# A Griffin-style decoder layer on one core: the product with w_out made from seven products per unit instead of eight

## The chip, the cores and the metric

The kernel runs on one core of a Trainium2 chip. The metric is the device time of one execution in microseconds (us), and less is better. TensorE (PE) multiplies, ScalarE (ACT), VectorE (DVE) and GpSimd (POOL) do elementwise work, and SyncE (SP) only issues transfers.

## The reference, cut to what matters

```python
y_nsa = nsa_attention(...)                       # 512 tokens
y_fox = fox_attention(...)
merged = (jax.nn.sigmoid(m_a) * (y_nsa @ w_branch_nsa[layer])
         + jax.nn.sigmoid(m_b) * (y_fox @ w_branch_fox[layer]))
x = x + merged @ w_out[layer]                    # 512x2048 times 2048x2048
h = rms_norm(x, ffn_norm_g[layer])
u, v = jnp.split(h @ w_up[layer], 2, axis=-1)    # 2048 x 11264
u = causal_dwconv(u, conv_w[layer], conv_b[layer])
x = x + (jax.nn.gelu(u) * v) @ w_down[layer]
```

## The kernel before

Every fp32 product is made of three matmuls. Each operand is split into a high part (rounded by ScalarE with a copy to fp32r) and a low part (VectorE subtracts the high part from the original), and TensorE adds high times high, high times low and low times high. So each weight tile costs one ScalarE copy and one VectorE subtraction.

The products of the input projection, of w_up and of w_down are already done by a Strassen-Winograd scheme: of a 2x2 block product seven products of sums of blocks are made instead of eight, and the weight sums are made by VectorE, GpSimd or in DRAM. Only the attention merge and the product with w_out are plain.

**The end of the merge** (`merge(S_BB, 1)`). Eight passes of 48 matmuls leave `merged`, transposed (features on the partitions), in the fp32 tile m32, two feature tiles to a pass. After each pass VectorE multiplies by the gates and adds. `merged_hi` and `merged_lo` split each finished quarter of m32 into the tile hl.

**The product with w_out before.** Four groups g of 512 output columns, four weight slots of 1 MB (4 row tiles of w_out) to a group. Here hl is the stationary operand and a row of 512 weights the moving one; the four token tiles accumulate in banks 0 to 3. Weights come through w_raw, w_hi and w_lo, two buffers each. After a group `wo_add` adds x to the banks (x_new), ScalarE sums the squares for the norm, stores x_new to x1_dram, and PE transposes x_new (`x1_transposes`, 16 transposes) into banks 4 to 7, from which ScalarE (`wo_trans`) writes m32 again, one quarter to a group, scaled by the norm's gain. While the last group is multiplied, `h2_hi` and `h2_lo` already split quarters 0 to 2 of the new m32 for the next product.

**The start of the w_up product.** PE first makes two plain blocks from slots `up_v` and `up_u` (k tiles 0 to 15 each, three matmuls to a tile). In between stand the last transposes and a broadcast of the norm's factors (`rs_rep2`), which waits for `rep_ok`: all squares, a square root and reciprocals. Only then `period(1)` of the seven-product scheme starts, one period of 19.9 us for each of 43 units.

GpSimd meanwhile issues `sums_in_dram`, steps of transfers that add blocks of w_down in DRAM: 8 of them beside the product with w_out, 16 beside the w_up product. The order of the instructions on each engine is written out by hand, and semaphores join the engines.

Of the kernel before, what the change touches and what calls it, by code (L numbers as in the profile page):

```python
# [210 lines left out]
def build(nc, x, attn_norm_g, w_in, cmp_pos_k, cmp_w1_k, cmp_w2_k, cmp_pos_v, cmp_w1_v, cmp_w2_v,  # L211
# [181 lines left out]
    def sem(name):  # L393
# [48 lines left out]
    xr_loaded, wo_done, x1_add, x1_sq, x1_put, x1t_ps, x1t_read = (  # L442
        sem(n) for n in ("xr_loaded", "wo_done", "x1_add", "x1_sq", "x1_put", "x1t_ps", "x1t_read"))
# [18 lines left out]
    x_raw_in, X_RAW_BASE = n0_in + n1_in, [n * (21 + b + AFTER_LOADS[b]) for n in (16, 32) for b in range(2)]  # L462
    wo4 = w_out[0].rearrange("(s k p) n -> s p k n", p=P, k=4)
# [341 lines left out]
    def _(pe):  # L805
# [425 lines left out]
        def wo_slot(c, per, i, sub, free):  # L1231
            slot_tokens(slot(c, per, i), 0, 4 * sub, 4, h_hi, h_lo, sub == 0, sub == 3, wo_done, free)

        def x1_transposes(g):
            pe.wait_ge(x1_add, g * 4 + 4)
            for k in range(4):
                pe.wait_ge(x1t_read, g * 4 + (k + 1))
                for t in range(TOK):
                    last = nc.tensor.transpose(pb[4 + k][:, t * P:t * P + P], x1_new[:, t, k * P:k * P + P], ident[:])
                last.then_inc(x1t_ps, 1)  # L1240

        pe.wait_ge(ml_ok, 1)
        wo_slot(S_WO, 0, None, 0, lambda t: (br_read[1], 9 if t < 2 else 10))
        pe.wait_ge(ml_ok, 4)
        with pe.Fori(0, 3) as g:
            for sub in range(1, 4):
                wo_slot(S_WO + sub, 4, g, sub, None)
            wo_slot(S_WO + 4, 4, g, 0, lambda t: (x1_add, g * 4 + (t + 1)))
            x1_transposes(g)
        for sub in range(1, 4):  # L1250
            wo_slot(S_WO + 12 + sub, 0, None, sub, None)
# [17 lines left out]
        pe.wait_ge(x1t_read, 20)  # L1269
# [1593 lines left out]
```

## Time and profile before

| | |
|---|---|
| time, median of 3 | 2674.56 us (2671.62 to 2675.38) |
| the profiled execution | 2674.09 us, span 2672.3 us, mean granted clock 0.996 |
| PE busy | 2635.6 us, 99% of the span |
| DVE, ACT, POOL busy | 2018.1, 1228.3, 497.6 us |
| product with w_out on PE | 1172.5 to 1351.5 us |
| norm's factors ready (`rs_rep`) | 1367.7 us |

The share of an engine says only how long it was busy. What a change is worth is read from the stretch in which it lies: from which engine ends the waits there. In the lists of operations in order of time the first number is the start, the second the duration; pipelined operations of one engine overlap a little, so the distance between two starts is less than the duration.

### The profile page before, as it was taken

What the parts mean: (1) busy time and instruction counts of PE and PEld (TensorE: products, weight loads), DVE (VectorE), ACT (ScalarE), POOL (GpSimd) and SP (SyncE); (2) the same over time, 40 slices, a digit from 0 to 9 for tenths busy, and PEclk for the clock granted to TensorE, in tenths of its full rate; (3) what the DMA queues carried; (4) which work ended last, traced back from release to release, by engine and by line L of the source; (5) the groups of instructions that cost most, each with busy time, mean ns of one, the idle gap of its engine ahead of it and who ended that gap; (6) DMA issues with size and microseconds to landing.
All of it is one profiled execution on the core that took longest, in us unless ns stands there. A gap on an engine that the chain in (4) does not pass through costs nothing.

```text
span 2672.3 us, 39866 instructions
## 1 busy us (share of the span) xinstructions
PE 2635.6 (99%) x14729; PEld 2278.1 (85%) x14729; DVE 2018.1 (76%) x2565; ACT 1228.3 (46%) x1618; POOL 497.6 (19%) x354
## 2 busy tenths in 40 slices
PE   8999999999999999999999999999999999999998
PEld 6899999988888877888888999999999998888886
DVE  5899899875554344542289999999999998888876
ACT  6444444434444244422355555555555544444445
POOL 0144444431443121220001111000000000000002
PEclk9999999999999999999999999999999999999999
DMA  7565665666666589879628888744344446666664
GB/s 224 148 193 177 195 182 176 199 191 180 157 162 182 173 245 257 231 239 242 194 87 215 206 197 203 157 125 122 106 132 115 107 114 236 223 231 223 221 211 150
DMA packets 499163, 489.54 MB, mean 183 GB/s; under 512 B 11589, under 2 KB 376790, under 8 KB 498281
## 3 DMA queue, kind: packets, MB, share of 16 engines
q1 hardware_dynamic: 454855, 367.14, 46.2%
q0 software_dynamic: 36112, 106.36, 16.5%
q10 hardware_dynamic: 8114, 14.95, 1.5%
q8 instruction: 50, 0.82, 0.1%
q14 instruction: 32, 0.26, 0.0%
HBM read 425.46 MB, written 127.96 MB: 207 GB/s over the span
## 4 chain that ended last, share of the span: by engine, by line
PE 91%; DVE 3%; DMA 2%; ACT 2%; issue 1%; POOL 0%; SPq 0%; ACTq 0%; DVEq 0%; POOLq 0%
PE bank L861 23%; PE bank L870 14%; PE bank L1358 14%; PE bank L863 11%; PE bank L811 8%; PE bank L813 8%; PE bank L812 8%; PE bank L1106 2%; PE bank L1100 1%; DMA k_f<-p_dram 1%; DMA w_raw<-in_w_in_dram 1%; DVE ring_lo L2391 0%; DMA w_raw<-in_cmp_w_v_dram 0%; DMA a_in<-a_dram 0%; ACT sq_junk L1408 0%
## 5 line engine op out<-in xcount | busy, mean ns | idle before, releaser
L861 PE MATMUL bank<-hl,ring_hi 128*128 128x512 f32 x1032 | 368.4, 398 | 0.5 <-ACT v_sb L1756 0.5
L1358 PE MATMUL bank<-fold_hi,y_slot 128*128 128x512 f32 x1120 | 345.0, 389 | 0.0
L863 PE MATMUL bank<-hl,ring_lo 128*128 128x256 f32 x1032 | 289.8, 281 | 0.0
L1358 PEld LDWEIGHTS bank<-fold_hi,y_slot 128*128 128x128 f32 x1120 | 210.2, 188 | 43.8
L1852 ACT ACTIVATE fold_hi<-x_raw 128x1024 fp32r<-128x1024 f32 x140 | 148.5, 1062 | 202.0 <-PE bank L1358 199.8
L1944 DVE TENSOR_TENSOR w_lo<-w_raw,w_hi 128x2048 fp32r<-128x2048 f32 x59 | 136.7, 2317 | 137.8 <-ACT w_hi L1376 137.7
L861 PEld LDWEIGHTS bank<-hl,ring_hi 128*128 128x128 f32 x1032 | 194.0, 188 | 46.9 <-ACT v_sb L1756 0.7
L2795 POOL TENSOR_TENSOR v_sb<-v_sb,conv_t 128x512 f32<-128x512 f32 x44 | 68.4, 1554 | 876.0 <-ACT conv_t L1770 862.6
L1732 ACT ACTIVATE ring_hi<-s_a 128x1024 fp32r<-128x1024 f32 x129 | 137.0, 1062 | 202.0 <-PE bank L863 104.5
L1358 PE MATMUL bank<-fold_lo,y_slot 128*128 128x512 f32 x560 | 217.8, 389 | 0.0
L861 PE MATMUL bank<-hl,q_ring_hi 128*128 128x512 f32 x600 | 214.4, 399 | 2.1 <-issue 1.7
L863 PEld LDWEIGHTS bank<-hl,ring_lo 128*128 128x128 f32 x1032 | 195.0, 189 | 0.0
L2570 DVE TENSOR_TENSOR fold_lo<-x_raw,fold_hi 128x1024 fp32r<-128x1024 f32 x140 | 172.1, 1230 | 24.3 <-ACT fold_hi L1852 24.3
L811 PE MATMUL bank<-hl,w_hi 128*128 128x512 f32 x448 | 181.0, 404 | 4.0 <-DVE w_lo L1954 3.8
L1376 ACT ACTIVATE w_hi<-w_raw 128x2048 fp32r<-128x2048 f32 x59 | 113.0, 1916 | 156.5 <-PE bank L813 137.2
L813 PE MATMUL bank<-hl,w_lo 128*128 128x512 f32 x448 | 175.5, 392 | 0.0
L812 PE MATMUL bank<-hl,w_hi 128*128 128x512 f32 x448 | 175.2, 391 | 0.0
L863 PE MATMUL bank<-hl,q_ring_lo 128*128 128x256 f32 x600 | 168.5, 281 | 0.0
L2391 DVE TENSOR_TENSOR ring_lo<-raw,ring_hi 128x1024 fp32r<-128x1024 f32 x129 | 162.9, 1264 | 4.7 <-ACT ring_hi L1732 2.5
L2391 DVE TENSOR_TENSOR ring_lo<-s_a,ring_hi 128x1024 fp32r<-128x1024 f32 x129 | 157.5, 1221 | 5.4 <-ACT ring_hi L1732 5.3
L1440 ACT ACTIVATE q_ring_hi<-q_sum 128x1024 fp32r<-128x1024 f32 x75 | 79.6, 1061 | 162.3 <-DVE q_sum L2049 95.0
L1732 ACT ACTIVATE ring_hi<-raw 128x1024 fp32r<-128x1024 f32 x129 | 136.3, 1057 | 26.0 <-PE bank L870 24.8
(391 smaller groups left out, 7023.8 us busy)
## 6 DMA issues: line engine op xcount, KB each, us to landing
raw<-in_w_up_dram SPq DMA_DIRECT2D x43, 1024.0 KB, 7.2
raw<-in_w_up_dram SPq DMA_DIRECT2D x86, 512.0 KB, 7.6
w_s<-in_w_down_dram POOLq DMA_DIRECT2D x30, 1024.0 KB, 12.6
x_raw<-in_w_down_dram SPq DMA_DIRECT2D x30, 1024.0 KB, 5.1
w_raw<-in_w_in_dram SPq DMA_DIRECT2D x26, 1024.0 KB, 7.6
raw<-in_w_in_dram SPq DMA_DIRECT2D x25, 1024.0 KB, 8.6
raw<-in_w_in_dram SPq DMA_DIRECT2D x50, 512.0 KB, 7.2
x_raw<-w_s SPq DMA_DIRECT2D x20, 1024.0 KB, 5.4
```

Source lines behind the costliest of these rows:

```text
L811: mm(dst, l_hi, r_hi, start=first, stop=False)
L812: mm(dst, l_hi, r_lo, start=False, stop=False)
L813: return mm(dst, l_lo, r_hi, start=False, stop=final)
L861: mm(pb[bank][:], hi[:, w], high_low(y[0][:, k, :], y[1][:, k, :]), start=first and k == 0, stop=False, skip_group_check=True)
L863: last = mm(pb[bank][:, 0:TH], lo[:, w], y[0][:, k, :], start=False, stop=k == KH - 1, skip_group_check=True)
L870: last = mm(pb[bank][:, 0:TH], left[:, w], y[z][:, k, :], start=first and k == 0 and n == 0, stop=k == KH - 1 and n == 2, skip_group_check ...
L1358: last = mm(pb[banks[tt]][:], y[:, z, k, tk], right[:, w], start=first and k == 0 and m == 0, stop=k == 3 and m == 2, skip_group_check=True)
L1732: A(ring_hi[b][:], src, ACT.Copy).then_inc(piece_hi, 1)
L1852: A(fold_hi[k % RING][:], x_raw[b][:, 1024 * h:1024 * h + 1024], ACT.Copy).then_inc(piece_hi, 1)
L1944: V.tensor_tensor(w_lo[:, s.par, :], w_raw[:, s.par, :], w_hi[:, s.par, :].bitcast(F32), ALU.subtract).then_inc(w_ready, 1)
L2391: V.tensor_tensor(ring_lo[b][:], src, ring_hi[b][:].bitcast(F32), ALU.subtract).then_inc(piece_ok, 1)
L2570: V.tensor_tensor(fold_lo[b][:], x_raw[FOLD_AT[p, n] % 4][:, 1024 * h:1024 * h + 1024], fold_hi[b][:].bitcast(F32), ALU.subtract).then_inc ...
```

## The change

Each unit n of 512 output columns is now made of seven products over 256 columns (i, two halves) and 256 tokens (l, two halves), and each product in two halves h of the rows (4 k tiles from each half of the reduction). That makes 56 steps of 24 matmuls whose moving operand has 256 columns. Units 0 to 2 do all seven products of h = 0 and then of h = 1; unit 3 alternates h within each product. The transposed `merged` is combined into T1 to T4 (`wo_t_add`, `wo_t_hi`, `wo_t_lo`), weight sums are made by VectorE (`wo_add1`, `wo_add2`, `wo_add4`) and GpSimd (`wo_add`), the pieces go through a ring of four (`wo_high`, `wo_low`), and eleven additions per unit (`wo_out`) put the seven banks onto x in wo_acc. Since T2 and T4 use the place of m32, the transposed results of units 0 to 2 cannot be put there: each is copied to x1t_out, stored to x1t_dram (12 stores of 256 KB) and loaded back into m32 at the end (3 loads of 1 MB). The eight steps of `sums_in_dram` move into the w_up product.

```diff
+WO_ORDER = ("P1", "P2", "P5", "P6", "P3", "P7", "P4")
+WO_LAST = ("P1", "P5", "P6", "P4", "P7", "P2", "P3")
+WO = [(n, h, p) for n in range(3) for h in range(2) for p in WO_ORDER] + [(3, h, p) for p in WO_LAST for h in range(2)]
...
-        with sp.Fori(0, 4) as i:
-            for s4 in range(4):
-                load(slot(S_WO + s4, 4, i), wo4[s4][:, :, ds(i * 512, 512)], n=512)
...
+        store_x1(2)
+        for k in range(4):
+            store_x1t(2, k)
+        sp.wait_ge(prod_done, wo_product(3, 1, "P5"))
+        load_acc(3)
+        sp.wait_ge(piece_ok, wo_product(3, 0, "P2"))
+        sp.wait_ge(pool_add, wo_pool("add3", 6))
+        sp.wait_ge(s_add, wo_sum("add4", 6))
+        load_cols(slot(S_UP), wup, D_FF)
+        load_cols(slot(S_UP + 1), wup, 0)
+        sp.wait_ge(prod_done, wo_product(3, 1, "P4"))
+        for b in range(2):
+            sp.wait_ge(o_put[b], 16 * 11 + 16 * 6)
+        for k, done in enumerate((g_in[0], g_in[1], q_in)):
+            sp.dma_start(m32[:, 4 * k:4 * k + 4, :], x1t_dram[4 * k:4 * k + 4].rearrange("k p t -> p k t")).then_inc(done, 16)
...
+        def wo_step(n, h, p):
...
+            pe.wait_ge(piece_ok, QKV_PRODUCTS + j + 1)
+            for tt in range(2):
+                tk = slice(tt * P, tt * P + P)
+                dst = pb[bank][:, 256 * tt:256 * tt + 256]
+                for k in range(4):
+                    w = slice(256 * k, 256 * k + 256)
+                    for m, (z, right) in enumerate(((0, q_ring_hi[ring]), (0, q_ring_lo[ring]), (1, q_ring_hi[ring]))):
+                        last = mm(dst, y[z][:, 4 * h + k, tk], right[:, w], start=h == 0 and tt == 0 and k == 0 and m == 0,
+                                  stop=h == 1 and k == 3 and m == 2, skip_group_check=True)
+            last.then_inc(prod_done, 1)
...
+        for j, (n, h, p) in enumerate(WO):
+            wo_step(n, h, p)
+            k = j - 14 * n - 1
+            if n and 0 <= k < 4:
+                pe.wait_ge(acc_add, 11 * n)
+                if 4 * (n - 1) + k:
+                    pe.wait_ge(x1t_read, 4 * (n - 1) + k)
+                x1_transpose(n - 1, k, 7)
+            if (n, h, p) == (3, 0, "P3"):
+                pe.wait_ge(acc_add, acc_count(3, "U10"))
+                pe.wait_ge(x1t_read, 12)
+                x1_transpose(3, 2, 7)
+                x1_transpose(3, 3, 6)
...
+        pe.wait_ge(ml_ok, 6)
+        pe.wait_ge(acc_add, acc_count(3, "P2"))
+        slot_cols(up_v, 0, range(0, 8))
+        pe.wait_ge(acc_add, acc_count(3, "P3"))
+        x1_transpose(3, 0, 5)
+        x1_transpose(3, 1, 2)
         pe.wait_ge(ml_ok, 7)
-        pe.wait_ge(x1_add, 14)
-        slot_cols(up_v, 0, range(0, 8))
-        x1_transposes(3)
...
+            if n == 3 and k == 12:
+                dve.wait_ge(prod_done, wo_product(3, 1, "P2"))
+                lo(slot(S_UP))
+                h2_lo(1)
+                dve.wait_ge(ml_ok, 6)
+                V.tensor_tensor(r11, r12, r11, ALU.subtract).then_inc(t_add, 1)
+        wo_out(3, "P3")
+        h2_lo(2)
+        lo(slot(S_UP + 1))
+        h2_lo(3)
```

The instructions of an engine in their order, with the semaphores that each waits for, show three places. First VectorE, from the gate products of the last merge pass on. Before:

```order
L2307 TENSOR_TENSOR gate_t_94<-bank,gate_t_94 128x512
L2308 TENSOR_TENSOR m_53<-m_53,gate_t_94 128x512 [waits dve_own]
L1944 TENSOR_TENSOR w_lo<-w_raw,w_hi 128x2048 [waits w_hi_done]
L2316 TENSOR_TENSOR hl<-m_53,hl 128x2048 [waits mh_ok]
```

The same place of the changed kernel (q_sum is the weight sum, q_ring_lo the low part of a piece, m32r a low part of T4, m_53 is m32):

```order
L2534 TENSOR_TENSOR gate_t_94<-bank,gate_t_94 128x512
L2535 TENSOR_TENSOR m_53<-m_53,gate_t_94 128x512 [waits dve_own]
L2565 TENSOR_TENSOR m32r<-m_53,m32r 128x4x256 [waits yh_part]
L2621 TENSOR_TENSOR q_sum_146<-raw_121 128x1024 [waits w_used,n1_in0]
L2571 TENSOR_TENSOR q_ring_lo_142<-q_sum_146,q_ring_hi_138 128x1024 [waits piece_hi]
L2625 TENSOR_TENSOR q_sum_146<-q_sum_146,raw_120 128x1024 [waits piece_ok]
L2575 TENSOR_TENSOR hl<-m_53,hl 128x2048 [waits mh_ok]
L2571 TENSOR_TENSOR q_ring_lo_143<-q_sum_146,q_ring_hi_139 128x1024 [waits piece_hi]
L2629 TENSOR_TENSOR q_sum_146<-raw_120,q_sum_146 128x1024 [waits piece_ok]
```

Where one weight subtraction and one split of hl stood, there are now sums and pieces in turn, each sum waiting for the piece before it.

The second place is SyncE's list at the end of the product with w_out. Before, it holds the loads of the first w_up weights:

```order
L704 DMA raw_116<-in_w_up_dram 128x16x128 [waits w_used]
L707 DMA raw_117<-in_w_up_dram 128x8x128 x2
L499 DMA w_raw<-in_w_up_dram 128x16x128 [waits w_ready] x2
```

In the changed kernel these stand behind the last stores and around the reload of m32 (raw_122 and raw_123 are the buffers of unit 1):

```order
L789 DMA x1t_dram<-x1t_out_118 128x512 [waits x1t_read]
L781 DMA x_new<-in_x_dram 128x4x512 [waits prod_done]
L560 DMA w_raw<-in_w_up_dram 128x16x128 [waits w_ready,s_add,piece_ok,pool_add]
L560 DMA w_raw<-in_w_up_dram 128x16x128 [waits w_ready]
L828 DMA m_53<-x1t_dram 128x4x512 [waits o_put1,o_put0,prod_done]
L828 DMA m_53<-x1t_dram 128x4x512 x2
L831 DMA raw_122<-in_w_up_dram 128x16x128 [waits s_add,pool_add,piece_ok]
```

The three loads of 1 MB into m32 are new and stand behind two of w_up; the first of these now waits for a piece.

The third place is VectorE's list from the split of the first new quarter to the reduction of the squares. Before, with three quarters already split when the last additions come:

```order
L2372 TENSOR_TENSOR x_new<-bank,xr 128x512 [waits w_used]
L1944 TENSOR_TENSOR w_lo<-w_raw,w_hi 128x2048 [waits w_hi_done]
L2391 TENSOR_TENSOR ring_lo_122<-raw_116,ring_hi_118 128x1024 [waits piece_hi]
L2396 TENSOR_TENSOR s_a_127<-raw_117 128x1024 [waits n1_in1,x1_sq]
L2386 TENSOR_TENSOR hl<-m_53,hl 128x2048 [waits mh_ok]
L2477 TENSOR_REDUCE st<-st 128x4 [waits x1_sq]
```

In the changed kernel:

```order
L2658 TENSOR_TENSOR hl<-m_53,hl 128x2048 [waits mh_ok]
L2654 TENSOR_TENSOR x_new<-bank,x_new 128x2x256 [waits acc_add,prod_done]
L2157 TENSOR_TENSOR w_lo<-w_raw,w_hi 128x2048 [waits w_hi_done,prod_done]
L2658 TENSOR_TENSOR hl<-m_53,hl 128x2048 [waits mh_ok]
L2699 TENSOR_TENSOR m_53<-m_53 128x8x256 [waits ml_ok]
L2654 TENSOR_TENSOR x_new<-bank,x_new 128x2x256 [waits acc_add,prod_done]
L2658 TENSOR_TENSOR hl<-m_53,hl 128x2048 [waits mh_ok]
L2157 TENSOR_TENSOR w_lo<-w_raw,w_hi 128x2048 [waits w_hi_done]
L2658 TENSOR_TENSOR hl<-m_53,hl 128x2048 [waits mh_ok]
L2707 TENSOR_TENSOR t_155<-m_53,t_155 128x8x256 [waits yh_part]
L2711 TENSOR_TENSOR ring_lo_128<-raw_122,ring_hi_124 128x1024 [waits piece_hi]
L2716 TENSOR_TENSOR s_a_133<-raw_123 128x1024 [waits n1_in1,x1_sq]
```

The reduction of the squares (L2787) is the next row there. All four splits of hl and the first low part of T1 (t_155) now stand ahead of it and behind the last units' additions.

## Rows read from the trace of the kernel before

**Rows 1.** Page, busy time of each engine over the span.

```profile
PE 2635.6 (99%) x14729; PEld 2278.1 (85%) x14729; DVE 2018.1 (76%) x2565; ACT 1228.3 (46%) x1618; POOL 497.6 (19%) x354
```

**Rows 2.** Busy time in the w_out stretch: start:end, length, PE, clock, DMA, GB/s.

```profile
1172.50:1351.50 179.00, 179.00 (x816) 1.00 0.78 214
```

**Rows 3.** Timeline of PE in that stretch, two starts 53 matmuls apart.

```profile
1299.76 0.39 PE L811 MATMUL bank<-w_hi,hl 128*128 128x512 f32 x1
...
1311.77 0.39 PE L813 MATMUL bank<-w_hi,hl 128*128 128x512 f32 x1
```

**Rows 4.** The chain that ended last: transposes, copies, and two narrow products a period apart.

```profile
1317.61 1.75 PE bank L1239 x16
...
1358.81 2.33 ACT m L1706 x4
1361.15 1.93 ACT hl L1727
...
1382.95 1.14 DVE s L2407
...
1600.58 2.87 PE bank L870 x24
...
1620.47 2.88 PE bank L870 x24
```

**Rows 5.** Timeline of DVE: behind the last merge pass; squares' reduction; factors; two 2048-column operations.

```profile
1175.39 2.29 DVE L1944 TENSOR_TENSOR w_lo<-w_raw,w_hi 128x2048 fp32r<-128x2048 f32 x1
...
1365.31 0.18 DVE L2477 TENSOR_REDUCE st<-st 128x4 f32<-128x16 f32 x1
...
1367.04 0.64 DVE L2480 COPY rs_rep<-st 128x128 f32<-128x128 f32 x4
1367.59 2.29 DVE L2484 TENSOR_TENSOR m<-m 128x2048 f32<-128x2048 f32 x1
1369.79 2.29 DVE L2485 TENSOR_TENSOR m<-m 128x2048 f32<-128x2048 f32 x1
```

**Rows 6.** Timeline of ACT: squares, a piece, the copies from the transposes' banks.

```profile
1353.97 0.61 ACT L1697 ACTIVATE sq<-x_new 128x512 f32<-128x512 f32 x1
...
1354.79 0.63 ACT L1697 ACTIVATE sq<-x_new 128x512 f32<-128x512 f32 x1
...
1357.75 1.06 ACT L1732 ACTIVATE ring_hi<-raw 128x1024 fp32r<-128x1024 f32 x1 [0.55 <-ACT sq L1697]
```

**Rows 7.** Costliest groups of the page: a GpSimd operation on 512 columns.

```profile
L2795 POOL TENSOR_TENSOR v_sb<-v_sb,conv_t 128x512 f32<-128x512 f32 x44 | 68.4, 1554 | 876.0 <-ACT conv_t L1770 862.6
```

**Rows 8.** Timeline of GpSimd and of DVE where both work at once.

```profile
1140.59 2.77 POOL L2729 TENSOR_SCALAR nb_late<-nb_late 128x1024 f32<-128x1024 f32 x1 [6.59 <-DMA nb_late<-in_w_down_dram]
...
1140.81 1.36 DVE L2308 TENSOR_TENSOR m<-m,gate_t 128x512 f32<-128x512 f32 x1
```

**Rows 9.** DMA, 1312 to 1352 us and 2215 to 2240 us: rates in 40 slices; issues, us to landing.

```profile
GB/s 225 387 403 268 348 410 371 314 290 290 291 288 290 206 168 314 338 220 9 8 0 0 16 0 182 301 345 218 4 0 0 0 0 0 0 0 0 0 0 0
...
w_raw<-in_w_up_dram SPq DMA_DIRECT2D x2, 1024.0 KB, 5.7
...
GB/s 0 0 62 147 403 403 413 374 301 370 396 347 131 301 144 7 0 0 0 0 0 52 111 292 413 413 410 403 403 390 367 102 88 95 262 354 390 406 396 390
...
xs<-x_dram SPq DMA_DIRECT2D x2, 1024.0 KB, 6.0
```

**Rows 10.** Busy time in short stretches around two gaps of PE (clock behind ACT and POOL).

```profile
562.00:570.00 8.00, 5.57 (x45) 5.25 (x44) 4.70 (x6) 2.66 (x4) 1.24 (x2) 1.00 0.43 148
...
621.00:625.00 4.00, 3.41 (x17) 3.42 (x18) 3.54 (x6) 3.85 (x6) 0.00 (x0) 0.57 0.61 158
```

**Rows 11.** Timeline of PE: the matmul behind the second gap.

```profile
621.59 0.48 PE L811 MATMUL bank<-w_hi,xs_hi 128*66 128x256 f32 x1 [2.63 <-DVE w_lo L1944]
```

**Rows 12.** What PE waited for between 1150 and 1420 us: total, times, longest.

```profile
PE bank L870 <- ACT v_sb L1748: 0.6, 1, 0.6
PE bank L1271 <- DVE rs_rep L2480: 0.3, 1, 0.3
```

More of the change, by code:

```diff
@@ L461, in build @@
     wbr = [w_branch_nsa[0].rearrange("(k p) n -> p k n", p=P), w_branch_fox[0].rearrange("(k p) n -> p k n", p=P)]
-    x_raw_in, X_RAW_BASE = n0_in + n1_in, [n * (21 + b + AFTER_LOADS[b]) for n in (16, 32) for b in range(2)]
-    wo4 = w_out[0].rearrange("(s k p) n -> s p k n", p=P, k=4)
+    x_raw_in, X_RAW_BASE = n0_in + n1_in, [n * (21 + b + done[b]) for n, done in ((16, AFTER_V_LOADS), (32, AFTER_LOADS)) for b in range(2)]
+    wo8 = w_out[0].rearrange("(a h k p) n -> p h a k n", p=P, a=2, h=2)
     wdn = w_down[0].rearrange("(k p) n -> p k n", p=P)
@@ new lines, in store_x1t @@
+        def store_x1t(g, k):
+            sp.wait_ge(x1t_read, 4 * g + k + 1)
+            sp.dma_start(x1t_dram[4 * g + k], x1t_out[k % 2][:]).then_inc(o_put[k % 2], 16)
+        sp.wait_ge(w_ready, S_BB + 6 + 3)
+        load_wo_v(0)
+        sp.wait_ge(w_ready, S_BB + 7 + 3)
+        load_wo_u(0)
+        sp.wait_ge(w_used, S_BB + 7 + 3)
+        load_wo_v(1)
+        load_wo_u(1)
+        load_acc(0)
+        for n in range(3):
+            load_next_v(2 * n)
+            if n:
+                store_x1(n - 1)
+                store_x1t(n - 1, 0)
+                store_x1t(n - 1, 1)
+            load_next_u(2 * n)
+            if n:
+                store_x1t(n - 1, 2)
+                store_x1t(n - 1, 3)
+                sp.wait_ge(x1_put, 16 + 16 * n)
+                sp.wait_ge(x1_sq, 4 * n)
+                load_acc(n)
+            load_next_v(2 * n + 1)
+            load_next_u(2 * n + 1)
@@ L1228, in _ @@
         merge(S_BB, 1)
[L1231 to L1251, printed above, removed]
+        wo_y = {"P1": y11, "P2": y21, "P5": q_t1_, "P6": t2_, "P3": y22, "P7": t3_, "P4": t4_}
@@ new lines, in x1_transpose @@
+        def x1_transpose(g, k, bank):
+            for t in range(TOK):
+                last = nc.tensor.transpose(pb[bank][:, t * P:t * P + P], wo_acc[g // 3][:, t, k * P:k * P + P], ident[:])
+            last.then_inc(x1t_ps, 1)
+        for j, (n, h, p) in enumerate(WO):
[11 more added lines that the diff above has]
+                x1_transpose(3, 3, 6)
@@ L1735, in piece_x @@
             if row == 0:
[L1736 removed]
+                act.wait_ge(n0_in[m.r % 2], m.half * 16 + (16 * AFTER_V_LOADS[m.r % 2] + 16))
             else:
@@ L2374, in _, with wo_add1 @@
-        with dve.Fori(0, 3) as g:
-            for sub in range(1, 4):
-                lo(slot(S_WO + sub + 1, 4, g))
-            wo_add(g, slot(S_WO + 3, 4, g).n)
-            lo(slot(S_WO + 5, 4, g))
-        def y_lo_part(nth, dst, src, high):
-            dve.wait_ge(yh_part, 4 + nth)
-            V.tensor_tensor(dst, src, high.bitcast(F32), ALU.subtract).then_inc(y_part, 1)
+        def wo_add1(s):
+            V.tensor_tensor(wo_sum_of(s), raw[s % 2][1][:, 0, :], raw[s % 2][1][:, 1, :], ALU.add).then_inc(s_add, 1)
```

457 lines of the change are left out of this document (344 added, 113 removed).

## The prediction

> **What bounds the kernel now.** I read the busy shares first: PE 2635.6 of 2672.3 us, no other engine above 76% [rows 1]. Then the w_out stretch: PE is busy for all of its 179.0 us, at full clock [rows 2]. Then the list of PE's waits around it: between 1150 and 1420 us the largest is 0.6 us [rows 12]. So work taken from PE there shortens the span, and every wait put there lengthens it. The other engines are idle half of the stretch, and the question is only whether they deliver in time, since after 1367 us they already run close: the norm's factors came 0.3 us late [rows 12].
>
> **What the matmuls give.** Before there are 4 groups x 16 row tiles x 4 token tiles x 3 = 768 matmuls of 512 columns. Two starts 53 matmuls apart lie 12.01 us apart, 0.2266 us each [rows 3]: 174.1 us. The rest of the stretch are three sets of transposes, 1.75 us each [rows 4], 179.3 together, as measured. Now there are 56 steps x 24 = 1344 matmuls of 256 columns. Their nearest row is a narrow product of the w_up scheme, also 24 matmuls of 256 columns in threes with one tile used twice: 2.87 us [rows 4]. 56 of them are 161.0 us. So **-13.1 us**; the 64 transposes stay the same in number. Below, a matmul could cost half of a wide one (0.1133; 8.7 us less in all); above I see no reason.
>
> The Trainium skill, "TensorE: Matmul & The Clock Gate", section "Wait — 56ns, not 53.3ns?", gives N/2.4 GHz and about 2.5 ns for each matmul. By that, as an estimate, the saving would be 165.7 - 146.7 = 19 us, and the sum below 6 us lower. The rows here have more than that for each matmul, so the trace disagrees.
>
> **The other engines' prices.** VectorE: 1.14 us from start to start for 1024 columns [rows 4], about 1.22 to the result; 2.20 for 2048, 0.7 for 512 [rows 5]. ScalarE: 1.06 for a piece, 0.82 for a square [rows 6], 1.9 for 2048, 0.6 for a copy from a bank [rows 4]. GpSimd 1.55 for 512 [rows 7], so 3.1 for a sum of 1024. A middle unit costs VectorE 14 lows and 4 sums (20.5) and 11 outs (8): 29 of 42 us. It keeps up on average, so only places count where something stands in a queue.
>
> **Start of unit 0** (t = 0 at its first product, 1172.5). VectorE finishes the last gate additions at 2.9 [rows 5]. Then come T4's low part (4.0), the first sum (5.3), ScalarE's high (6.3), the low (7.6). P1 and P2 last until 5.8, so P5 is 1.8 late. Its sum ends at 8.8; meanwhile ScalarE splits the last quarter of m32 and VectorE follows with 2.2 (11.0), then the low of P6 (12.2): wanted at 10.5, 1.7 late. The next sum, a T sum and a low end at 15.6, wanted 15.1; a last one costs 0.3. Together 4.3. GpSimd's first sum runs beside the gate additions; in one such meeting a VectorE operation took 1.36 instead of 0.69 [rows 8], so **+5.0** (2 if VectorE's list moves faster, 7 if GpSimd hits it thrice).
>
> **Bank 7.** The four transposes of a unit now share one bank, so the second waits for ScalarE's copy of the first. ScalarE has before it a piece, a piece that waits for VectorE's low and sum (4.6), four squares (7.9), a piece (8.9) and the copy (9.5), and PE comes at 2 x 2.87 + 0.44 + 2.87 = 9.05. Twice 0.5; in the last unit GpSimd's sum (3.1, behind the last addition of unit 2) goes first and the copy ends at 11.0: 1.9. **+2.9** (0 to 5). The stores behind these copies have over 3 us.
>
> **The end of unit 3** (t = 0 at its start). Its steps on PE end at 44.8 (14 x 2.87, four transposes, 1.9 and 0.9 for two transposes more). SyncE stores the last transposed tile at 19.3, then loads x for unit 3, about 6 us as x1 from DRAM [rows 9], 25 to 26. Only then can VectorE do the five outs (3.4), and behind them stands the low of P2, 30, for which SyncE waits before the two w_up loads. Behind these, in the same list, stand the three reloads of m32. A w_up MB lands after 5.7, and queued ones move at 290 GB/s, 3.6 us; DRAM rows of 2 KB at 410, 2.6 us [rows 9]. So 30 + 5.7 + 3.6 + 3 x 2.6: the quarters of m32 land at 42, 44.5 and 47. ScalarE splits the second (46.4) and the weights (48.2), VectorE the weights (50.5) and the quarter (52.7). PE asks for both at 44.8: **+7.9**. Bounds: 4 if the low of P2 comes at 26 (ScalarE's piece, the earliest), 12 if the reloads go at the w_up rate and x comes 2 us later.
>
> Such a gap also costs clock. Around 564 us PE is idle for 2.43 of 8 us and the clock stays at 1.00; a wait of 2.63 us before 621.59 is followed by 0.57 over 4 us [rows 10, 11], which is 4 x 0.43 = 1.7 us of work less an idle part, so **+1.5** here.
>
> The Trainium skill says on the same page, "HAM oscillation — how this bites in real kernels", that waits on transfers between bursts re-throttle the engine. The second gap's row agrees; it would make the same +1.5 and speaks against this change.
>
> **The norm.** From 52.7 on PE does 24 matmuls (5.4, with the clock's part 7.1) and the last two tiles' transposes (60.7). Then in turn: two copies (61.4), ScalarE's split of the last quarter (63.3), two squares (65.0), the high part of T1 (66.8), VectorE's low part (69.0), piece (70.2), sum (71.3), and the reduction, roots and factors, 2.4 as before [rows 5]: 73.7. PE's cover behind the transposes is 36 matmuls, 8.2 us, to 68.9: **+4.8**, bounds 3 and 6. Before, T1 and the squares were done earlier, and this gap was 0.3, which is taken off. Behind the factors the lists are the same in both kernels. A clock fall after this second gap delays PE, but PE had a wait of 0.6 behind it [rows 12]; I take +0.4 (0 to 1.5).
>
> The 8 `sums_in_dram` move to periods of the w_up product that had none. A period is 19.9 us [rows 4] and 24 of 44 are used; hidden. If not, the first product from w_s waits, at over 400 us' distance.
>
> **Sum**: -13.1 + 5.0 + 2.9 + 7.9 + 1.5 + 4.8 - 0.3 + 0.4 = +9.1. Against the profiled execution (2674.09 us, as the median within 0.5) that is **2683 us**.
>
> **The rivals.**
> 1. *Forecast*: the reload and the norm stand open at the end, 2683; its own range 2679 to 2689. 0.58.
> 2. *The reload comes in time* (not slower). If the second quarter is in SBUF by about 36, the 7.9 and the 1.5 vanish and the factors still come 4.8 late: about 2674. For it: DMA is idle in parts of that stretch before [rows 9], and in before four loads fit there. Against it: SyncE's list has the P2 wait ahead of all five. 0.20.
> 3. *The lists run ahead and only matmuls count* (faster). VectorE and ScalarE have a third of their time free; if they are early by 3 us wherever I let a queue wait, only the norm's 4.8 stays: -13.1 + 4.8 - 0.3 = -8.6, 2665. Against it: at the start and in bank 7 the chains are made of dependent rows. It decides where P5 of unit 0 starts within 0.5 us of P2's end. 0.10.
> 4. *The reload is much later*. If x for unit 3 or the w_up loads land as late as 15 us, because the stores of x1 and of the tiles stand in the same queue, the gap grows by 9: 2692. 0.12.
>
> **How the numbers follow.** A change of 0.2% (5.3 us) is about what a measurement tells. Faster than 2669: rival 3, 0.10. Same: rival 2 and the low edge of the forecast, 0.22. Slower than 2679.9: 0.68. The range leaves out half of rival 3's side and a part of 4's: 2669 to 2692.
>
> **What would show it.** In the changed profile PE should have narrow steps of 2.87 us without gaps in units 1 and 2, waits of 1.8 and 1.7 us at P5 and P6 of unit 0, a wait of some 8 us before `up_v` whose releaser is VectorE's low part (L2658) with DMA into m_53 before it in the chain, the clock at about half behind it, and a wait of some 5 us for rs_rep. Periods from unit 1 on should take 19.9 us as before. Wrong would be: steps that take longer than 2.87 (then the moving of weights of 256 columns costs more), or the reload landed by 36.

## The result, and the profile after

The changed kernel takes 2707.9 us (2707.5 to 2711.5, 4 runs), beside 2673.7 us for the kernel before: a ratio of 1.0128, 95% interval 1.0116 to 1.0140, or 34 us slower. The prediction said slower, by 9. The profiled execution has a span of 2706.0 us and a mean granted clock of 0.989. The page's busy times, to be read against [rows 1]:

```profile
PE 2637.1 (97%) x15305; PEld 2307.0 (85%) x15305; DVE 2125.5 (79%) x2666; ACT 1264.2 (47%) x1670; POOL 535.4 (20%) x369
```

PE's busy time did not fall, though there is less to multiply. Busy time by stretch (units 0, 1, 2, 3, and the rest up to `period(1)` at 1411.7; columns: window, length, PE, PEld, DVE, ACT, POOL busy, clock, DMA share, GB/s):

```profile
1171.80:1224.50 52.70, 44.25 (x338) 43.17 (x337) 48.73 (x37) 21.53 (x21) 13.70 (x5) 0.94 0.40 132
1224.50:1272.90 48.40, 43.94 (x355) 43.56 (x354) 37.20 (x34) 20.19 (x27) 9.92 (x4) 0.96 0.49 161
1272.90:1320.20 47.30, 43.89 (x354) 43.51 (x353) 34.18 (x31) 20.30 (x27) 7.48 (x3) 0.96 0.46 156
1320.20:1369.00 48.80, 44.67 (x362) 44.42 (x360) 28.33 (x28) 18.66 (x25) 7.18 (x3) 0.97 0.49 160
1369.00:1411.70 42.70, 28.30 (x115) 23.04 (x114) 32.83 (x29) 23.08 (x25) 0.00 (x0) 0.80 0.49 139
```

Where before there was one row with PE busy for all of its 179.0 us at clock 1.00 [rows 2], no unit is free of idle time now and none has the full clock. What PE waited for between 1150 and 1450 us (total, times, longest), which answers to [rows 12]:

```profile
PE bank L939 <- DVE hl L2658: 9.4, 1, 9.4
PE bank L1383 <- DVE q_ring_lo L2571: 8.5, 6, 3.5
PE bank L1389 <- ACT x1t_out L1891: 6.6, 3, 4.1
PE bank L1389 <- DVE wo_acc L2654: 5.4, 2, 4.0
PE bank L1427 <- DVE rs_rep L2790: 5.0, 1, 5.0
```

Together 34.9 us. L1383 is `wo_step`, L1389 the transposes, L939 the first w_up block (`up_v`), L1427 the broadcast of the norm's factors. VectorE (its low parts, its additions and the norm's factors) is the releaser of 28 of the 35. A step that waits for nothing takes what was forecast; PE's timeline at the start of one step and of the next:

```profile
1258.47 0.28 PE L1383 MATMUL bank<-q_ring_hi,q_t 128*128 128x256 f32 x1
...
1261.35 0.28 PE L1383 MATMUL bank<-q_ring_hi,m32r 128*128 128x256 f32 x1
```

2.88 us for 24 matmuls. So the matmuls were priced rightly, and the loss lies in waits and in the clock. The chain of work around the reload shows the mechanism forecast for it (start, duration, what):

```profile
1354.94 4.70 PE bank L1383 x39
1359.73 10.36 DMA m<-x1t_dram
1370.16 1.77 issue
1371.93 1.90 ACT w_hi L1532
1373.93 2.29 DVE w_lo L2157
1376.22 2.21 DVE hl L2658
1378.48 0.80 PE bank L939
1379.28 0.43 PE bank L940
...
1382.02 0.23 PE bank L941
```

The reload of m32 lands at 1370.1, ScalarE and VectorE split, and the first matmuls behind the gap take 0.43 us instead of 0.23: half of the granted clock, 1.2 GHz instead of 2.4.

One thing the prediction had priced too low shows in VectorE's timeline and, below it, in that of GpSimd:

```profile
1212.56 1.22 DVE L2565 TENSOR_TENSOR m32r<-m,m32r 128x1024 fp32r<-128x1024 f32 x1
1213.69 2.89 DVE L2654 TENSOR_TENSOR wo_acc<-wo_p,wo_acc 128x512 f32<-128x512 f32 x1
...
1217.64 0.68 DVE L2654 TENSOR_TENSOR wo_acc<-bank,wo_acc 128x512 f32<-128x512 f32 x1
1218.24 4.26 DVE L2571 TENSOR_TENSOR q_ring_lo<-raw,q_ring_hi 128x1024 fp32r<-128x1024 f32 x2
```

```profile
1212.79 3.25 POOL L3106 TENSOR_TENSOR q_sum<-raw 128x1024 f32<-128x1024 f32 x1 [16.39 <-DVE q_ring_lo L2571]
1217.89 2.40 POOL L3116 TENSOR_TENSOR s<-raw,raw 128x1024 f32<-128x1024 f32 x1 [1.86 <-DVE q_ring_lo L2571]
```

An addition that takes 0.69 us alone takes 2.89 beside a GpSimd sum, and two low parts 4.26 instead of 2.35. The addition ends 0.55 us after GpSimd's sum (1216.59 and 1216.04), the first of the low parts 1.08 us after it (1221.37 and 1220.29): both as if they had run only when GpSimd was done. GpSimd makes 15 such sums (L3106, L3116) in this product.

### The profile page after: what moved, and what is told of

It reads as the page before. It is cut to its first block, busy times and chain, and to the rows that moved or that the text cites. A ratio compares the mean times of both kernels' runs of the same rounds, so it can differ in the third digit from the quotient of the medians.

```text
span 2706.0 us, 41194 instructions
## 1 busy us (share of the span) xinstructions
PE 2637.1 (97%) x15305; PEld 2307.0 (85%) x15305; DVE 2125.5 (79%) x2666; ACT 1264.2 (47%) x1670; POOL 535.4 (20%) x369
## 3 DMA queue, kind: packets, MB, share of 16 engines
q1 hardware_dynamic: 470839, 381.82, 47.4%
## 4 chain that ended last, share of the span: by engine, by line
PE 87%; DVE 6%; ACT 3%; DMA 2%; issue 2%; POOL 0%; SPq 0%; ACTq 0%; DVEq 0%; POOLq 0%
PE bank L989 22%; PE bank L998 14%; PE bank L1514 14%; PE bank L991 11%; PE bank L939 6%; PE bank L941 6%; PE bank L940 6%; PE bank L1383 2%; PE bank L1234 2%; DVE q_ring_lo L2571 1%; PE bank L1228 1%; DMA k_f<-p_dram 1%; DMA w_raw<-in_w_in_dram 1%; DVE wo_acc L2654 0%; ACT q_ring_hi L1830 0%
## 5 line engine op out<-in xcount | busy, mean ns | idle before, releaser
L1514 PEld LDWEIGHTS bank<-fold_hi,y_slot 128*128 128x128 f32 x1120 | 210.3, 188 | 43.7
L939 PE MATMUL bank<-hl,w_hi 128*128 128x512 f32 x448 | 182.6, 408 | 12.6 <-DVE hl L2658 9.4
L2912 DVE SCALAR_TENSOR_TENSOR x<-bank,st,x 128x512 f32<-128x512 f32 x140 | 104.7, 748 | 42.2 <-PE bank L1514 42.0
L989 PEld LDWEIGHTS bank<-hl,q_ring_hi 128*128 128x128 f32 x600 | 112.8, 188 | 29.2 <-issue 1.7
## 6 DMA issues: line engine op xcount, KB each, us to landing
w_s<-in_w_down_dram POOLq DMA_DIRECT2D x30, 1024.0 KB, 12.4
```

The source lines that it names most:

```text
L939: mm(dst, l_hi, r_hi, start=first, stop=False)
L989: mm(pb[bank][:], hi[:, w], high_low(y[0][:, k, :], y[1][:, k, :]), start=first and k == 0, stop=False, skip_group_check=True)
L1514: last = mm(pb[banks[tt]][:], y[:, z, k, tk], right[:, w], start=first and k == 0 and m == 0, stop=k == 3 and m == 2, skip_group_check=True)
L2912: V.scalar_tensor_tensor(d, pb[fold_banks(p, n)[tt]][:], rr[:, m:m + 1], d, ALU.mult, ALU.add).then_inc(fold_add, 1)
```

## The experiments

All kernels are compared by their medians and by **the stretch** in the profiled execution from the first matmul of the product with w_out to the first of `period(1)`: 1172.5 to 1376.9 before, 204.4 us; 1171.8 to 1411.7 after, 239.8 us. It leaves out what varies ahead of it. Behind it, the kernel before takes another 1295.4 us and the changed one 1294.3.

A stretch is read from one execution, and unit 2 alone varies by 1.5 us in it: it takes 47.4 us in the changed kernel and 47.3 in "norm early", but 45.9 in "reload first", "reload split" and "clock cover", which are the same as the changed kernel up to there. PE waits about 1.4 and 2.0 us in unit 2 in all five. Behind the second wait the granted clock falls in the first two and not in the other three. The windows of the step behind it, in the changed kernel and then in "reload split":

```profile
1286.19:1290.92 4.73, 4.73 (x30) 4.73 (x29) 3.40 (x2) 1.11 (x3) 2.38 (x1) 0.66 0.50 192
```

```profile
1282.56:1287.30 4.74, 4.74 (x43) 4.74 (x42) 3.95 (x3) 2.52 (x4) 2.41 (x1) 1.00 0.52 199
```

In the same 4.7 us PE has 30 matmuls in the one and 43 in the other. So where an edit lies behind unit 2, its gain is read from the part behind unit 3, which takes 42.7 us in the changed kernel.

| kernel | median us | ratio to before (95%) | stretch us |
|---|---|---|---|
| changed | 2707.9 | 1.0128 (1.0116 to 1.0140) | 239.8 |
| GpSimd sums with one input | 2696.9 | 1.0092 (1.0075 to 1.0108) | 231.4 |
| all sums on VectorE | 2699.8 | 1.0097 (1.0080 to 1.0114) | 232.9 |
| reload first | 2700.8 | 1.0102 (1.0085 to 1.0119) | 232.6 |
| squares spread | 2702.2 | 1.0110 (1.0093 to 1.0127) | 233.9 |
| norm early | 2701.2 | 1.0109 (1.0093 to 1.0124) | 233.0 |
| clock cover | 2707.7 | 1.0129 (1.0113 to 1.0144) | 241.2 |
| reload split | 2697.6 | 1.0095 (1.0079 to 1.0110) | 228.3 |
| spread lists | 2702.8 | 1.0107 (1.0091 to 1.0122) | 235.7 |
| spread lists, norm, reload | 2688.6 | 1.0056 (1.0042 to 1.0069) | 220.2 |
| the same, sums reordered | 2673.8 | 1.0004 (0.9995 to 1.0013) | 203.4 |
| the same, P7's sums on GpSimd | 2677.4 | 1.0013 (1.0003 to 1.0022) | 206.2 |
| first sum early | 2674.2 | 1.0004 (0.9995 to 1.0013) | 203.7 |

The theory at the start (A): GpSimd's two-input sums hold VectorE up, its lists come late, and the waits are long enough to halve the clock. The rival (B): the order in the lists does it, and GpSimd is beside the point.

**GpSimd's sums with one input.**

```diff
-                G.tensor_tensor(wo_sum_of(s), r[1][:, 0, :], r[1][:, 1, :], ALU.add).then_inc(pool_add, 1)
+                G.tensor_scalar(wo_sum_of(s), r[1][:, 0, :], 1.0, None, ALU.mult).then_inc(pool_add, 1)
```

and the same at the sum for P7; the second summand of 15 sums is left out.

> The changed kernel, with GpSimd's 15 weight sums made from one operand each (a copy of the first summand of the same size, so the second summand of these sums is left out). Theory A: GpSimd's two-input sums (2.4 us each) hold VectorE's two-input operations up to their whole length, the lists come late, and the waits are long enough to halve the clock. Then the VectorE operations of 2.3 to 4.3 us beside GpSimd's sums shrink to at most 1.9, and unit 0 falls from 52.4 to about 46, units 1 to 3 from 48 to about 45: 10 to 15 us less, some 2695. Rival B: the lists' own order does it (unit ends with eleven outs, four squares before the copies), GpSimd is beside the point: within 3 us of 2708.

The stretch shrinks by 8.5 us, 6.2 of them in unit 0. The same two places of VectorE's timeline:

```profile
1205.94 1.52 DVE L2654 TENSOR_TENSOR wo_acc<-wo_p,wo_acc 128x512 f32<-128x512 f32 x1
...
1209.13 2.91 DVE L2571 TENSOR_TENSOR q_ring_lo<-raw,q_ring_hi 128x1024 fp32r<-128x1024 f32 x2
```

GpSimd's operations take longer than before (2.77 us and more), and still they hold VectorE up by 0.83 and 0.56 us instead of 2.20 and 1.91. So theory A is right as far as it goes. It does not go as far as expected: in units 1 and 3 the waits for the last addition (3.3) and for x1t_out (4.5) stay. These belong to B.

**All sums on VectorE.** The 15 sums move into VectorE's list, each directly behind the piece that frees its buffer:

```diff
+                if x in ("P3", "P7") and m < 3:
+                    if (x, 2 * m + g) != ("P7", 6):
+                        wo_pool_sum({"P3": "add1", "P7": "add3"}[x], 2 * m + g + 1)
```

> All of the changed kernel's weight sums are made by VectorE, GpSimd makes none. VectorE gets 15 x 1.14 us more of its own work, about 4 us to a unit, and no more blocks. Theory A: a block costs about 2.1 us each, more than the sum itself, so this is faster by 3 to 10 us (2698 to 2705). Rival B (VectorE's lists are late because of what stands in them): the lists get longer, and the time goes up by 3 to 8 us.

The stretch is 7.0 us shorter, though VectorE has 17 us more work of its own.

**Squares one by one.**

```diff
-            if n and k == 1:
-                act.wait_ge(acc_add, 11 * n)
-                for tt in range(TOK):
-                    square(n - 1, tt)
             if n and 2 <= k < 6:
                 x1t_high(n - 1, k - 2, k - 2)
+                if k == 2:
+                    act.wait_ge(acc_add, 11 * n)
+                square(n - 1, k - 2)
```

> ScalarE's four squares of a unit, until now in one block ahead of the first copy from bank 7, stand one by one behind the four copies. Rival B: the waits of units 1 to 3 for x1t_out (2.0, 4.1, 0.5 us) and the half clock behind them are due to this block (3.3 us): 5 to 9 us less, about 2701. Theory A: the copies wait for pieces that GpSimd and VectorE hold up, the squares stand where ScalarE is idle: less than 3 us.

5.9 us less in the stretch, 3.7 of them in unit 2, where the wait of 2.00 us for x1t_out and the slow step behind it are gone. The slow step, 1.5 us, is also missing in kernels that don't change anything there, so 2.2 us of the 3.7 are sure. B holds too: a part of the loss is the order in ScalarE's list.

**Reload first**, then **reload split.** In SyncE's list the three reloads move ahead of the two w_up loads; in the second kernel two of them do, the third goes between the w_up loads, and in VectorE's list T1's first sum moves behind the last addition. The second kernel's edit in SyncE's list:

```diff
+        reload(0, g_in[0])
+        reload(1, g_in[1])
         sp.wait_ge(piece_ok, wo_product(3, 0, "P2"))
...
         load_cols(slot(S_UP), wup, D_FF)
+        reload(2, q_in)
         load_cols(slot(S_UP + 1), wup, 0)
```

> SyncE's list alone: the three reloads of m32 stand ahead of the wait for the low of P2 and of the two w_up loads. If the first step of the prediction on the end of unit 3 is right (the place in the queue is what costs), the wait of 9.4 us for L2658 and the slow matmuls behind it (1.4) go, and what comes next is the w_up weights' split, at most 2 us late: about 2699. The norm's wait stays at 5 us. If the reload is late because of the stores ahead of it or because of VectorE's list, less than 3 us is won.

> The changed kernel with SyncE's list as in the run with all changes: two reloads of m32, the first w_up weights, the third reload, the second weights; T1's first sum behind the last addition. The run with all reloads first kept a wait of 3.5 us for L2658, with ScalarE's copy of the w_up weights late ahead of it. If that landing was what remained, the wait is below 1 us now and the kernel takes 10 to 12 us less than the changed one: 2697. If the wait stays at 3.5, the split of hl on VectorE is what ends it.

With the reloads first, the wait for L2658 falls from 9.4 to 3.5 us and the stretch by 7.2, of which 6.0 lie behind unit 3. The chain names what is left:

```profile
1344.97 17.90 PE bank L1383 x149
1362.86 0.64 issue
1363.50 1.92 ACT w_hi L1532
...
1365.51 2.29 DVE w_lo L2157
1367.81 2.21 DVE hl L2658
```

ScalarE's copy of the w_up weights starts only at 1363.5, and VectorE has hl's split behind theirs. In the split list the wait is 0.8 us. The stretch is 11.6 us shorter than in the changed kernel, of which 10.3 lie behind unit 3 (32.4 us instead of 42.7), and the medians differ by 10.3. So the order of the transfers is the cause: SyncE's list alone gives 6.0 us, its split form with T1's sum out of the way nearly all. What T1's sum has of the last 4.3 us was not tried by itself.

**Norm early.** The last squares, the reduction and the factors directly behind the last addition:

```diff
         h2_lo(2)
+        dve.wait_ge(x1_sq, 16)
+        link(V.tensor_reduce(mx[:, 0:4], ss.rearrange("p (g t) -> p t g", t=TOK), AX.X, ALU.add))
+        rstd(mx[:, 0:4], nmx[:, 0:4], nmx[:, 4:8], nmx[:, 8:12], rr[:, 0:4], 2)
...
         lo(slot(S_UP + 1))
```

> Of the changed kernel only the lists of VectorE and ScalarE behind the last product change: the last two squares, the reduction, the root and the factors stand directly behind the last addition (P3) and the split of the third quarter, ahead of the weights' split and of T1. Theory (the norm is late because four lists stand ahead of it): the wait of 5.05 us for rs_rep and the slow matmuls behind it (2.4 us, of which 1.1 was absorbed) go: about 6 us less, 2702. Rival: what is moved behind it (T1's parts, the first pieces of unit 1) is late instead, and period(1) waits: within 2 us of 2708.

As forecast: 6.9 us less in the stretch. The wait for rs_rep is gone, one of 1.0 us for w_lo stands in its place, and about 1 us comes back behind `period(1)` (v_sb, 1.3 and 0.8 us instead of 0.5 and 0.6).

**Clock cover.** Transposes of the identity fill the two late waits; they produce nothing:

```diff
+        pe.wait_ge(acc_add, acc_count(3, "P2"))
+        cover(96)
         pe.wait_ge(ml_ok, 6)
...
+        cover(48)
         pe.wait_ge(rep_ok, 3)
```

> The changed kernel with idle work for TensorE in its two late waits: 96 transposes of the identity (8.6 us by the 0.09 us that one takes in the trace) into the free bank 3 ahead of the wait for the reload, and 48 (4.3 us) ahead of the wait for rs_rep. They produce nothing and only fill the waits of 9.35 and 5.05 us. Theory: the half clock behind a wait comes from the idleness itself and costs 1.4 us behind the first and 1.3 to 2.4 behind the second: about 3 us less, 2705, and the granted clock stays at 1.00 there. Rival: the waits alone are the loss, the clock behind them is something else: 2708 or a little more, as the cover sticks out.

No gain in sum, but the two covers say different things (columns as in the stretches above):

```profile
1367.90:1372.00 4.10, 4.07 (x19) 4.07 (x20) 2.51 (x2) 3.87 (x7) 0.00 (x0) 0.50 1.19 291
1372.00:1376.00 4.00, 4.00 (x30) 4.00 (x29) 3.97 (x2) 3.84 (x3) 0.00 (x0) 0.76 0.44 109
...
1395.80:1401.00 5.20, 5.20 (x49) 5.11 (x47) 4.66 (x15) 1.77 (x3) 0.00 (x0) 1.00 0.01 3
1401.00:1410.00 9.00, 9.00 (x46) 7.61 (x45) 8.96 (x7) 2.98 (x2) 0.00 (x0) 1.00 0.00 0
```

The first cover had itself to wait 2.76 us for an addition, ran at 0.50 of the clock behind that wait, and took 13.4 us where 8.6 were meant (at full clock one transpose takes 0.109 us and not 0.09, so 96 of them need 10.5). It stuck out: from the end of the last product to the end of `up_v`'s first eight tiles PE took 5.3 us longer. The second one had no wait ahead of it. The clock stays at 1.00 through it and behind it, and from the end of `up_u`'s first eight tiles to `period(1)` it is 14.4 us instead of 17.1. That 2.7 us, won without any transfer or list changed, is the price of the clock behind one wait of 5 us. The forecast of 3 us less was for both covers; the first one took it back.

**Lists spread.** All sums on VectorE at places of their own, transposes one step later, squares one by one, a unit's last additions (U10, P4) behind the next unit's pieces. The split of `merged`'s last quarter comes later as well, and SyncE loads x for unit 3 ahead of two stores. From VectorE's list:

```diff
+            outs = {8: ("P1",), 9: ("P2",), 11: ("U2", "W"), 12: ("W01", "W11", "P3"), 13: ("P7", "U3")}
...
+            if n < 3 and k in (5, 8, 9, 10):
+                a, s = {5: ("add1", 2 * n + 1), 8: ("add3", 2 * n + 1), 9: ("add1", 2 * n + 2), 10: ("add3", 2 * n + 2)}[k]
+                wo_pool_sum(a, s)
```

> The changed kernel with all weight sums on VectorE, each placed where VectorE has room and not at once behind the piece before it; the last two additions of a unit behind the first pieces of the next; the transposes one step later; the squares one to a step; the split of the last quarter of merged three steps later. Forecast: minus 7 (sums on VectorE, measured), minus 6 (squares, measured), minus 5 (wait of 4.0 for the last addition and its half clock), minus 3 (unit 0): about 2687. Rival: VectorE is the bound in unit 0 (16 lows, 8 sums, T sums and lows 9.2, split 2.2, outs 8: 43 us against 40) and over its unit ends whatever the order: 2697.

> The lists of the run before (spread sums, later transposes), and with them the early norm, and SyncE's list with two reloads first, then the first w_up weights, the third reload, the second weights. Forecast: 2687 minus 9.4 and 1.4 (reload) minus 6 (norm) = 2670, range 2664 to 2680, so about the time of the kernel before (2673). If VectorE stays the bound at the unit ends: 2680.

Both forecasts missed. The lists alone took 2702.8 us where 2687 was expected, with a stretch of 235.7 us, longer than with the sums on VectorE alone. The forecast had added the parts up, and the new list made a wait of its own: a sum directly ahead of the low part of its own piece (VectorE's timeline):

```profile
1200.72 1.22 DVE L2639 TENSOR_TENSOR q_sum<-raw 128x1024 f32<-128x1024 f32 x1
1203.07 1.23 DVE L2571 TENSOR_TENSOR q_ring_lo<-q_sum,q_ring_hi 128x1024 fp32r<-128x1024 f32 x1 [1.13 <-ACT q_ring_hi L1831]
```

Sum, ScalarE's copy and low part make a chain of 3.6 us a step, against 2.88 of PE. And PE waited 9.8 us, at three places, for the last addition of a unit. With reload and norm in their new order the stretch falls by another 15.5 us, near the 16.8 that the second forecast gave these two; but it started from 2687, and so 2688.6 us lies outside its 2664 to 2680.

**Sums reordered.** Now no sum stands ahead of its own piece's low part, and P4's addition goes ahead of add4:

```diff
+            if n < 3 and k == 5:
+                wo_pool_sum("add1", 2 * n + 1)
...
             if j + 3 < len(WO):
                 wo_low(j + 3)
+                if n and k == 0:
+                    wo_out(n - 1, "P4")
```

> The run before (all lists changed, 2688.6), with VectorE's list put in another order once more: no weight sum stands directly ahead of the low part of its own piece (there VectorE waits 1.12 us for ScalarE's copy, eight times in unit 0), the sum for P7 first of all, and the last addition of a unit ahead of add4. Forecast: unit 0 from 52.0 to about 46, unit 1 from 49.2 to 43 (its wait of 4.5 for the last addition and the half clock behind it go), unit 3 5 us less; and as TensorE now arrives 16 us earlier at the w_up product's first periods while VectorE's work there is the same, some 2 to 4 us are given back there: 2675 (2670 to 2680). Rival: VectorE has more work than time in unit 0 whatever the order: 2684.

2673.8 us: 34 us below the changed kernel, the same as the kernel before. The forecast of 2675 holds as a sum and not in each part: unit 1 took 45.0 us where 43 was expected, and of the 2 to 4 us to be given back against the run before it only 0.3 were. The stretch is 1.0 us shorter than in the kernel before the change, and behind it 2.5 us are lost to that kernel, where VectorE is late at the start of the w_up product. Its windows (four units, the end, and a part of the w_up product's start):

```profile
1171.30:1218.10 46.80, 42.04 (x338) 40.71 (x336) 44.02 (x41) 21.54 (x21) 0.00 (x0) 1.00 0.47 158
1218.10:1263.05 44.95, 42.61 (x355) 42.06 (x354) 35.54 (x37) 19.84 (x27) 0.00 (x0) 1.00 0.49 165
1263.05:1305.10 42.05, 42.05 (x355) 42.05 (x354) 33.36 (x35) 19.96 (x27) 0.00 (x0) 1.00 0.52 176
1305.10:1348.70 43.60, 43.22 (x362) 42.85 (x360) 35.95 (x36) 24.91 (x33) 0.00 (x0) 1.00 0.61 198
1348.70:1374.70 26.00, 24.27 (x115) 19.82 (x115) 22.63 (x24) 15.05 (x15) 0.00 (x0) 1.00 0.71 196
...
1389.69:1394.16 4.47, 4.46 (x17) 3.82 (x17) 4.47 (x5) 3.76 (x5) 0.00 (x0) 0.62 0.57 164
```

The clock is 1.00 in all of the stretch, with waits of up to 1.9 us still there. Behind it, at 1389.69, a wait of 1.81 us for v_sb is followed by 0.62: 16 matmuls take 4.3 us instead of 2.8. PE is busy for 194.2 us in the stretch, where the changed kernel had 205.1 and the one before 204.1. PE does the same in this kernel and in the changed one, so the 10.9 us between them are matmuls at half the clock, and a little for slower restarts.

**P7's sums on GpSimd again**, in these lists:

> As the first kernel of this call (the lists in the new order), but the eight sums for P7 are again made by GpSimd (two inputs, 2.4 us each), which takes 8 x 1.14 us from VectorE's list. Theory A (a GpSimd sum with two inputs blocks VectorE's two-input operations for its length, more than the sum costs VectorE): slower by 4 to 10 us than with the sums on VectorE. Rival (VectorE's own work is the bound, the block is rare): faster by 3 to 6 us.

3.6 us slower by the medians and by the spans (2676.2 and 2672.6), just below what theory A expected and against the rival's sign; the intervals against the kernel before overlap in part. It lies in unit 0, 51.1 us instead of 46.8, with a wait of 3.54 us for P5, half the clock behind it, and a second wait of 2.17. The first sum stands beside the gate products (VectorE, then GpSimd):

```profile
1171.79 0.69 DVE L2538 TENSOR_TENSOR gate_t<-bank,gate_t 128x512 f32<-128x512 f32 x1 [2.27 <-PE bank L946]
1172.51 2.30 DVE L2539 TENSOR_TENSOR m<-m,gate_t 128x512 f32<-128x512 f32 x1
```

```profile
1171.86 2.40 POOL L3133 TENSOR_TENSOR s<-raw,raw 128x1024 f32<-128x1024 f32 x1 [7.43 <-PE bank L946]
```

The operation that reads a bank takes its 0.69 us, the next one, with both inputs in SBUF, 2.30 instead of 0.69. Those 1.61 us are the ones by which PE waits longer for P5 (3.54 instead of 1.93). In the other units (44.1, 42.0 and 43.0 us against 45.0, 42.0 and 43.7) GpSimd's sums cost nothing, since VectorE has room there.

**First sum early.** add1(0) ahead of the last gate products, T4's low part later, and u_sb ahead of a piece at the w_up start:

> The lists in the new order (2673.8), with three more moves on VectorE: the first weight sum ahead of the last gate products and T4's low part behind the second sum, so that the piece for P5 of unit 0 is ready about 1.1 us earlier; T1's second sum behind P3's piece; and at the start of the w_up product the broadcast factors are copied before T1's sums and the first output u_sb is written ahead of a piece, which should take away TensorE's wait of 1.4 us there. If VectorE's lateness is what still costs, all of it shows on TensorE: the wait of 1.93 us becomes 0.8, those of unit 1 (0.9 and 1.25, with half clock behind) go, and 1.4 at the w_up start: 5 to 8 us less, 2667. If the remaining waits come from the chain sum, copy, low part (3.6 us a step against 2.88), only 1 to 3 us go: 2672.

Nothing: 2674.2, so neither forecast holds. (The half clock that the expectation puts behind the two waits of unit 1 is not there: that unit's window has 1.00 in the run before.) PE's wait for P5 falls from 1.93 to 0.72 us, and one of 1.44 us appears ahead of P2 of the second half, where there was none. Unit 0 takes 47.2 us instead of 46.8, with VectorE busy 44.0 of them. This speaks for VectorE's own work as the bound of unit 0: what is given to one piece is taken from a later one. No GpSimd sum holds VectorE in these two runs, and its 44.0 us are more than the 40.3 us that 14 steps need. At the w_up start the 1.4 us likewise came back as a longer wait for v_sb (2.4 instead of 1.8).

## Why the prediction was right and wrong

The direction came out, and so did the matmuls: 2.88 us a step against 2.87, so **-13.1** stands. The reload and the norm came out as well. What failed are the terms for the lists of VectorE and ScalarE: the start of unit 0 and bank 7, forecast at 7.9 us together and measured at 30.0, with half the clock behind the waits as a part of both. Each term with what it measured (-13.1 + 12.4 + 17.6 + 10.8 + 7.4 = 35.1, beside 35.4 in the stretch; 1.1 of it is absorbed behind `period(1)`):

- **Start of unit 0, forecast +5.0, measured +12.4** (52.6 us against 14 x 2.875). The row that priced GpSimd beside VectorE [rows 8] was of a GpSimd operation with one input: 0.67 us. The new sums have two and cost up to 2.2 each. With that, P5 was 3.53 us late instead of 1.8 (1.93 where no sum stands beside the gate products), P6 was in time and P4 2.52 late. Behind the first wait PE ran at half the clock, 2.4 us in one step, a loss that the prediction had only for the reload and the norm. It lacked a sum, too: "it keeps up on average" was worked out for a middle unit (29 of 42 us). Unit 0 also has T sums, T lows and hl's last split: VectorE's busy time there is 48.7 of 52.7 us, with the time that GpSimd held it, and 44.0 of 46.8 in the best order, where 14 steps need 40.3. So here VectorE's work, and not only its order, looks like the bound.
- **Bank 7, forecast +2.9, measured +17.6 over units 1 to 3.** The mechanism was seen (squares and pieces ahead of the copy), not its neighbour: the first transposes need the last addition of the unit before, and that stands in VectorE's list behind a low part, three additions, another low part and add4. It cost 3.95 and 1.41 us. ScalarE's copies cost 0.5, 2.0 and 4.1. Behind the waits of 3.95, 2.00 and 4.12 us the next steps ran at half the clock, about 1.5 us each, which makes most of the rest. The sentence that failed is "without gaps in units 1 and 2".
- **Reload, forecast +7.9 and +1.5, measured +9.4 and +1.4.** Right in place, chain and size, though both dates behind it slipped: from unit 3's start VectorE was done at 58.2 us instead of 52.7, and PE asked at 48.9 instead of 44.8, since the wait of 4.12 us at bank 7 delayed both. The split list takes 10.3 us away behind unit 3.
- **Norm, forecast +4.8 - 0.3 + 0.4, measured 5.05 - 0.3 + 2.7 before `period(1)`, 1.1 of it absorbed later**. Right; the early norm takes 6.9 us off the stretch. The clock fall behind it was too small in the sum.
- **Periods** from unit 1 on take their 19.9 us, and `sums_in_dram` is hidden: the part behind `period(1)` is 1294.3 us, 1.1 less than before.

The changed kernel's 35.4 us of the stretch split, within 0.2, as 34.6 us more waiting (34.9 against 0.3), 10.9 us of half clock, and 9.9 us less PE work (194.2 in the best order against 204.1; not all of the 13.1; that transposes interrupt more steps and PE restarts after each wait is the likely reason, not shown by itself). So the clock, forecast at 1.5 to 1.9 us, was a quarter of the loss.

The Trainium skill, page "TensorE: Matmul & The Clock Gate", section "HAM oscillation — how this bites in real kernels", was drawn on for the reload alone; the trace agrees for the long waits above (half the clock behind 2.8, 3.5, 4.0, 4.1, 5.1 and 9.4 us), most of which are waits for another engine's list and not for a transfer. The Trainium skill's page "SBUF — State Buffer", section "SBUF: two separate sides", says that a VectorE operation with two SBUF inputs and a GpSimd operation that reads SBUF exclude each other for a whole instruction. The trace agrees for GpSimd sums of two inputs (VectorE held 1.9 to 2.2 us), not for those of one input, which held it 0.6 to 0.8 of their 2.77 us. The prediction did not use it.

Left open: whether the remaining loss in unit 0 can be undone by work taken from VectorE. The kernels that gave sums to GpSimd had less of VectorE's own work there, but with GpSimd's hold in exchange; "first sum early" only moved work. None took work away without that hold.

## What to carry to other kernels

When a change takes work from the bounding engine and gives it to the second one, add up the second one's work for each stage, the first and last above all, and walk its list against the bounding engine's dates at every stage boundary; "on average" hides both. Price each forecast wait of several microseconds with the clock loss behind it (here 1.4 to 3 us each; a wait of about 2 us cost 1.5 or nothing), and look for the price of two engines working at once in a row with the same number of SBUF inputs. When lists are rearranged, keep a sum and the piece made from it apart by an independent operation, and don't add single gains: two parts worth 7 and 6 us alone gave 4 together in the first new order.

## What the hardware showed unexpectedly

- A GpSimd sum of 128x1024 with two SBUF inputs (2.40 us) holds a VectorE operation with two SBUF inputs beside it to its end: 2.89 us for 0.69, ending 0.55 us after the sum, and 3.13 us for 1.22, ending 1.08 us after it. It goes the other way too: the sum from 1212.79, begun beside a low part of VectorE, takes 3.25 us. The VectorE operation that reads a bank (0.69 us at 1171.79, beside the sum from 1171.86) was not lengthened. A GpSimd operation of the same size with one input takes 2.77 us or more and lengthens VectorE's by 0.56 and 0.83 only.
- Idle transposes keep the clock only if nothing waits ahead of them: behind a wait of 2.76 us they ran at half the clock themselves, 5.2 us for 24 against 2.6 at full clock.
- Waits of about 2 us go both ways. Behind 2.00 us in unit 2 the clock fell in the changed kernel and not in "reload split". Behind 2.5 us ahead of P4 in unit 0 it was the other way round: 2.82 us from the step's first matmul to its last in the changed kernel, 4.32 in "reload split". In the best order waits of 0.2 to 1.9 us left the clock at 1.00 in the stretch, and one of 1.81 us behind it did not. What decides is not shown.
